# adaLN modulation vectors computed as rows with the weight matrix as the moving operand, then transposed

## The edit

`ada_w` is loaded in 8 row blocks of 128 rows, each 128x3072 float32 (1536 KB) and contiguous in each row. The two vectors are now the stationary operand (128 rows, 2 columns) and `ada_w` is the moving one, 512 columns at a time: 6 matmuls for each block, which accumulate in six PSUM banks over the 8 blocks. VectorE then adds the bias (now given as two equal rows) in six additions of 2x512, and 24 small float32 matmuls against a 2x2 identity turn the rows into the layout that the later phases read. One VectorE copy brings them to SBUF.

```diff
-        wb = Rot([(ar.alloc([128, 8, 128], F32, "adaw"), Buf()) for _ in range(3)])
-        abT = ar.alloc([128, 24], F32, "abT")
+        wb = Rot([(ar.alloc([128, 3 * D], F32, "adaw"), Buf()) for _ in range(3)])
+        row = ar.alloc([2, 3 * D], F32, "modrow")
+        brow = ar.alloc([2, 3 * D], F32, "brow")
...
-        psM, bM = self.ps[0]
-        aw = Lw['ada_w'].rearrange("(k p) c -> p k c", p=128)
+        for k in range(8):
+            w, bw = wb.next()
+            s.dma('sp', w, Lw['ada_w'][k * 128:(k + 1) * 128, :], writes=[bw])
+            for cc in range(6):
+                pk, bpk = self.ps[cc]
+                s.op('pe', (lambda w=w, k=k, cc=cc, pk=pk: lambda e: e.matmul(
+                    pk[0:2, 0:512], lhsT=self.scT[:, k, :], rhs=w[:, cc * 512:(cc + 1) * 512],
+                    start=(k == 0), stop=(k == 7)))(), reads=[bw, self.b_const], writes=[bpk])
+        for cc in range(6):
+            pk, bpk = self.ps[cc]
+            s.op('dve', (lambda cc=cc, pk=pk: lambda e: e.tensor_tensor(
+                out=row[:, cc * 512:(cc + 1) * 512], in0=pk[0:2, 0:512], in1=brow[:, cc * 512:(cc + 1) * 512],
+                op=ALU.add))(), reads=[bpk, b_small], adds=[b_row])
+        psT, bpT = self.ps[6]
         for j in range(24):
-            w, bw = wb.next()
-            s.dma('sp', w, aw[:, :, j * 128:(j + 1) * 128], writes=[bw])
-            for k in range(8):
-                s.op('pe', (lambda w=w, k=k, j=j: lambda e: e.matmul(
-                    psM[:, 2 * j:2 * j + 2], lhsT=w[:, k, :], rhs=self.scT[:, k, :],
-                    start=(k == 0), stop=(k == 7)))(),
-                    reads=[bw, self.b_const], writes=[bM])
+            s.op('pe', (lambda j=j: lambda e: e.matmul(
+                psT[:, 2 * j:2 * j + 2], lhsT=row[0:2, j * 128:(j + 1) * 128], rhs=self.ident_f[0:2, 0:2],
+                start=True, stop=True))(), reads=[b_row, self.b_const], writes=[bpT])
...
-        s.op('dve', lambda e: e.tensor_tensor(
-            out=modT, in0=psM[:, 0:48].rearrange("p (j i) -> p j i", i=2),
-            in1=bc(abT.unsqueeze(2), [128, 24, 2]), op=ALU.add),
-            reads=[bM, b_small], writes=[bmod])
+        s.op('dve', lambda e: e.tensor_copy(out=modT, in_=psT[:, 0:48].rearrange("p (j i) -> p j i", i=2)),
+             reads=[bpT], writes=[bmod])
```

More of the change, by code:

```diff
@@ L297, in build @@
                 ada_w=self.din("ada_w%d" % l, [D, 3 * D]),
-                ada_bT=self.din("ada_bT%d" % l, [128, 24]),
+                ada_brow=self.din("ada_brow%d" % l, [2, 3 * D]),
                 norm_wT=self.din("norm_wT%d" % l, [128, 8]),
@@ L407, in phase_mod @@
         Lw = self.L[l]
-        wb = Rot([(ar.alloc([128, 8, 128], F32, "adaw"), Buf()) for _ in range(3)])
-        abT = ar.alloc([128, 24], F32, "abT")
+        wb = Rot([(ar.alloc([128, 3 * D], F32, "adaw"), Buf()) for _ in range(3)])
+        row = ar.alloc([2, 3 * D], F32, "modrow")
+        brow = ar.alloc([2, 3 * D], F32, "brow")
         nwT = ar.alloc([128, 8], F32, "nwT")
         tmp = ar.alloc([128, 8, 2], F32, "tmpm")
-        b_small = Buf()
-        s.dma('sp', abT, Lw['ada_bT'], adds=[b_small])
+        b_small, b_row = Buf(), Buf()
@@ L414, in phase_mod @@
+        s.dma('sp', brow, Lw['ada_brow'], adds=[b_small])
         s.dma('sp', nwT, Lw['norm_wT'], adds=[b_small])
-        psM, bM = self.ps[0]
-        aw = Lw['ada_w'].rearrange("(k p) c -> p k c", p=128)
-        for j in range(24):
-            w, bw = wb.next()
-            s.dma('sp', w, aw[:, :, j * 128:(j + 1) * 128], writes=[bw])
-            for k in range(8):
-                s.op('pe', (lambda w=w, k=k, j=j: lambda e: e.matmul(
-                    psM[:, 2 * j:2 * j + 2], lhsT=w[:, k, :], rhs=self.scT[:, k, :],
-                    start=(k == 0), stop=(k == 7)))(),
-                    reads=[bw, self.b_const], writes=[bM])
+        for k in range(8):
[6 more added lines that the diff above has]
+                    start=(k == 0), stop=(k == 7)))(), reads=[bw, self.b_const], writes=[bpk])
@@ L1443, in make_core_inputs @@
         m["ada_w%d" % l] = f(inp["ada_w"][l])
-        m["ada_bT%d" % l] = f(np.asarray(inp["ada_b"][l]).reshape(24, 128).T)
+        m["ada_brow%d" % l] = f(np.broadcast_to(np.asarray(inp["ada_b"][l])[None, :], (2, 3 * D)))
         m["norm_wT%d" % l] = f(np.asarray(inp["norm_w"][l]).reshape(8, 128).T)
```

## What the kernel has to compute

```python
def hybrid_layer(x, ctx, c, c_ctx, norm_w, ada_w, ada_b, w_in, ...):
    shift_l, scale_l, gate_l = jnp.split(jax.nn.silu(c) @ ada_w + ada_b, 3, axis=-1)
    shift_c, scale_c, gate_c = jnp.split(jax.nn.silu(c_ctx) @ ada_w + ada_b, 3, axis=-1)
    h_l = rms_norm(x, norm_w) * (1.0 + scale_l[:, None, :]) + shift_l[:, None, :]
    h_c = rms_norm(ctx, norm_w) * (1.0 + scale_c) + shift_c
    pl = split_proj(h_l @ w_in)
    pc = split_proj(h_c @ w_in)
    ...            # four mixers, then the output projection
    x = x + gate_l[:, None, :] * y_l
```

## The kernel as it stood

| what | value |
|---|---|
| median of three runs | 3443.86 us |
| profiled execution, its own time | 3442.65 us |
| span of its slowest core (core 1), first to last instruction | 3441.1 us |
| spans of all cores | 3402.4 to 3441.1 us |
| TensorE matmul busy, share of span | 2392.4 us (70%) |
| VectorE / ScalarE / GpSimd busy | 49% / 48% / 34% |
| mean granted TensorE clock, by core | 0.717 to 0.726 |
| line 421 (`phase_mod` matmuls), busy | 164.1 us, 768 matmuls |
| line 427 (bias addition at a phase's end), 128x48 float32 | 0.21 us each |
| line 1247, VectorE addition from PSUM, 128x512 float32 | 692 ns each |
| first transfer of `ada_w` issued / first of `wp` issued | 3.39 us / 183.65 us |

### One profiled run, no edit

The page is one execution under the profiler, slowest core; times in us unless marked ns, Lnnn a source line. Parts: engine busy times, 40 slices in busy tenths (PEclk is TensorE's granted clock), DMA queues, the critical chain, the costliest instruction groups (busy, mean ns, idle before and its releaser), DMA issues.

```text
span 3441.1 us, 60991 instructions; the slowest of 8 cores (3402.4 to 3441.1 us)
## 1 busy us (share of the span) xinstructions
PE 2392.4 (70%) x15324; PEld 1415.6 (41%) x15324; DVE 1697.7 (49%) x5281; ACT 1653.8 (48%) x3521; POOL 1162.3 (34%) x1902
## 2 busy tenths in 40 slices
PE   8929888855938738437591988886594865742689
PEld 8914444423525524215340444443352542421544
DVE  0014565644726548657331456555373645764722
ACT  0026666634736546435122766664473645543521
POOL 0012343440026546750312134435003654675001
PEclk9999999975555555556796999998555555555677
DMA  5563233323040030022696232322304012004188
GB/s 148 142 197 82 84 97 100 90 67 102 17 124 14 22 96 2 13 83 64 216 304 233 76 95 88 109 73 78 113 17 125 11 55 61 5 13 115 58 256 249
DMA packets 225482, 335.06 MB, mean 97 GB/s; under 512 B 31026, under 2 KB 168180, under 8 KB 219060
## 3 DMA queue, kind: packets, MB, share of 16 engines
q1 hardware_dynamic: 199444, 239.50, 23.9%
q0 software_dynamic: 25696, 91.65, 8.2%
HBM read 222.16 MB, written 108.93 MB: 96 GB/s over the span
## 4 chain that ended last, share of the span: by engine, by line
PE 53%; DMA 13%; ACT 11%; issue 8%; DVE 7%; POOL 5%; SPq 1%; ACTq 0%; DVEq 0%; POOLq 0%
PE psb L577 17%; PE psb L779 9%; PE psb L1244 6%; PE psb L421 5%; PE psb L808 5%; ACT arena L569 3%; DMA arena<-Ymix 2%; DMA arena<-wp 2%; PE psb L561 2%; SPq L152 1%; ACT arena L786 1%; DVE arena L798 1%; DMA arena<-Gs 1%; ACT arena L583 1%; PE psb L605 1%
## 5 line engine op out<-in xcount | busy, mean ns | idle before, releaser
L577 PE MATMUL psb<-arena 128*128 128x512 bf16 x3264 | 748.1, 387 | 90.4 <-ACT arena L583 90.4
L786 ACT ACTIVATE arena<-psb 128x512 bf16<-128x512 f32 (+1 forms) x888 | 456.1, 601 | 215.5 <-PE psb L779 214.7
L577 PEld LDWEIGHTS psb<-arena 128*128 128x128 bf16 x3264 | 320.7, 99 | 491.5 <-issue 149.2
L798 POOL TENSOR_TENSOR arena<-arena 128x128 bf16<-128x128 bf16 x624 | 256.3, 430 | 582.9 <-ACT arena L786 447.8
L779 PE MATMUL psb<-arena 64*128 64x256 bf16 x1760 | 385.3, 413 | 62.0 <-DMA arena<-CT 34.9
L798 DVE TENSOR_TENSOR arena<-arena 128x128 bf16<-128x128 bf16 x1120 | 262.1, 257 | 228.9 <-ACT arena L786 173.9
L808 PE MATMUL psb<-arena 128*128 128x65 bf16 x3056 | 240.2, 241 | 190.0 <-ACT arena L786 108.0
L808 PEld LDWEIGHTS psb<-arena 128*128 128x128 bf16 x3056 | 179.2, 125 | 308.7 <-issue 304.5
L779 PEld LDWEIGHTS psb<-arena 64*128 64x128 bf16 x1760 | 202.0, 135 | 158.0 <-issue 62.7
L1244 PE MATMUL psb<-arena 128*128 128x512 bf16 x1056 | 263.6, 408 | 0.0
L569 ACT ACTIVATE arena<-psb,arena 128x128 bf16<-128x128 f32 x544 | 240.8, 455 | 38.1
(11 more groups left out here) (158 smaller groups left out, 4226.6 us busy)
## 6 DMA issues: line engine op xcount, KB each, us to landing
arena<-xin SPq DMA_DIRECT2D x68, 512.0 KB, 5.4
arena<-X SPq DMA_DIRECT2D x66, 512.0 KB, 5.9
arena<-wp SPq DMA_DIRECT2D x16, 1552.0 KB, 8.8
arena<-ada_w SPq DMA_DIRECT2D x48, 512.0 KB, 4.7
X<-arena POOLq DMA_DIRECT2D x34, 512.0 KB, 7.1
arena<-Ymix SPq DMA_DIRECT2D x66, 256.0 KB, 7.2
Gs<-arena POOLq DMA_DIRECT2D x16, 1024.0 KB, 5.3
arena<-Gs SPq DMA_DIRECT2D x64, 256.0 KB, 5.3
```

Of the source, the lines that this page charges most:

```text
L577: s.op('pe', (lambda pm=pm, k=k, c=c: lambda e: e.matmul(pm[:, 0:512], lhsT=h_t[:, k, :], rhs=Wb[:, k, c * 512:(c + 1) * 512], start=(k == ...
L786: s.op('act', (lambda bk=bk, pt=pt, ncol=ncol: lambda e: e.activation(out=pt[:, 0:ncol], in_=bk[:, 0:ncol], func=AF.Exp))(), reads=[bbk], ...
L798: s.op(eng, (lambda pt=pt, c0=c0, typ=typ: lambda e: e.tensor_tensor(out=pt[:, c0:c0 + 128], in0=pt[:, c0:c0 + 128], in1=mtile(h, typ), op ...
```

## Forecast, written ahead of the run

TensorE and transfers, side by side, bound each modulation body at 42 to 45 us; with landing and tail a layer is near 59 us, both 122 us with the first 3.4, saving 62 us: 3384 us, range 3352 to 3430 us.

## Timing with the edit

Faster: a run takes 1.5% less time than it did.

The kernel after the change takes 3383.55 us (median of ten runs, 3379.38 to 3425.88), the kernel before 3439.79 us beside it (ten runs). The ratio is 0.9854, with a 95% interval of 0.9827 to 0.9880: 1.5% faster, about 50 us by the ratio. In some executions, whatever the kernel, the cores of one die show a lower granted clock and the time is some per cent longer; the ratios here leave these out, the medians do not, and the two medians lie 56 us apart.

A forecast was written before the change was run, and what follows sets the result against it.

The forecast's parts named there:

- Where the old time comes from: Two modulation phases at the start: 384 matmuls, 82.06 us in each, 0.214 us apiece, paid for loading 128x128 float32 weights.
- the first layer keeps clock 1.00 at its projection: After the modulation phases: the second layer's clock falls from 1.00 to 0.81 after a phase without matmuls, the first keeps 1.00.
- The new body: Main matmuls of each modulation layer: 42 us of matmuls beside 41 to 44 us of transfers, so 42 to 45 us.
- The landing of the first large block: In front of each modulation body: waiting for the first large block takes 8.8 us, against 6 before.
- The tail: Behind each modulation body: one exposed addition 0.7 us, 24 weight loads at 0.214 us (5.1 us), about 1 us of copies.
- The sum: Both modulation layers: near 59 us each, 122 us with the first 3.4 us; 184 - 122 = 62 us goes, 1.8%.
- the starting value: Length of the old modulation stretch, to layer 0's first weight transfer at 183.65 us, entered as 184 us.
- The way to a loss: Modulation phases: TensorE at half clock while waiting for large blocks; matmuls 1.7 us each, two phases about 195 us, kernel 3455 us.

## Afterwards

### Why the time came out near the prediction, on a wrong reading of the kernel before

The main cause of the 1.5% is TensorE's clock in the two phases that compute the modulation, together with transfers that can follow it. Before, each layer's 192 float32 matmuls with two moving columns took 82.06 us in 384 instructions of 0.214 us, which is the price at half clock (1.2 GHz). After, on the slowest core, 48 matmuls of 512 moving columns take 44.2 us: 96 instructions of 0.429 us at full clock (2.4 GHz), 41 us in all, and about 3 us more for the first seven, which still ran at half. At full clock both forms need nearly the same: 384 x 0.112 = 43 us and 96 x 0.429 = 41 us. The proof is the old form (weights stationary, two columns moving) right behind 20 wide matmuls (bf16, 512 moving columns): the same instruction took 0.112 us at clock 1.00 and 0.213 us at 0.50. And with two wide matmuls set behind each old one, the clock rose and stayed up to the end of the body, and the period fell from 1.09 to 0.57 us. As means of the eight cores the bodies (the stretches of main matmuls) lost 77.3 us in both layers, the waits for first blocks gained 6.2 us, the tails (bias additions, transposes and copies behind each body) 16.9 us, and 54.2 us were left.

The Trainium skill, "TensorE: Matmul & The Clock Gate", Part 1 (The HAM clock gate), says that the throttled state is the default and that activity releases it. The traces agree, with an addition: an engine shown as busy all the time is not enough. The phases before had TensorE busy without a gap (384 instructions in 82.06 us) and did not get the full clock; with two wide matmuls behind each narrow one it came, with one behind every second it did not.

Point by point:

- Where the old time comes from. The prediction said that the load of a 128x128 float32 weight is paid, at 0.214 us per matmul, at full clock, in four passes of 0.053 us. The load is what is paid, but 0.214 us is one of two instructions of a matmul, and at half clock. Two errors of a factor of two cancelled, so the figure looked consistent. This was the step that failed: what was written as work taken away was half clock taken away. The forecast did not suffer, because the old 82.06 us entered it as measured and not as explained. For the new form it took the full clock for granted, and that this held was luck: nothing in the reasons given says why the clock should be up.
- That the first layer keeps clock 1.00 at its projection. That was read from a column that shows 1.00 ahead of the first record. The clock was at half there, and the durations say so: 48 matmuls of 512 columns took 12.70 us at the start of the first projection in the kernel before and 10.36 us later. After the change they took 12.15 us, so nothing was lost there.
- The new body. 42 to 45 us was said, from 0.87 us a matmul and 283 to 304 GB/s; 44.2 us was measured on the slowest core and 43.4 as a mean, at 0.86 us a matmul. Right, the four passes too (0.215 us for bf16, 0.86 us for float32), though four times the 0.226 us that the prediction read for bf16 are 0.90 and not 0.87. TensorE set this length and did not wait for transfers. The start at half clock took the slack.
- The landing of the first large block. 8.8 us was said, 8.45 and 8.72 us were measured. Right.
- The tail. 6.8 us a layer was said: 0.7 for an addition, 5.1 for 24 loads, 1 for copies. Additions were right (0.69 us). The transposes took 9.0 us on the slowest core. They are 48 instructions, not 24, and at full clock these would take 48 x 0.112 = 5.4 us, near the 5.1 said: the two errors cancel here as well. The excess comes from the clock, which falls under them: 0.112 us each ahead of the fall, 0.213 us behind it, where 34 of the 48 ran. This is the mis-sized term, 4 us of the 4.7 us a layer by which the tail was short. The handovers between engines and the issue of the next small transfers, about 1 us, were left out too. The whole tail was 11.7 and 11.3 us on this core. On most cores the clock fell later and the transposes took 6.3 to 7.2 us; the mean tail was 10.0 us.
- The sum. 62 us was to go; 54 us went in the two phases as a mean of the cores, and 50 us by the ratio of the whole kernel (56 by the medians). The direction was right, and so was the place (the two bodies), but not the reason. Of the missing 8 us, 6 are the tails, 3.2 us a layer too long as a mean, and 2 are the starting value: 184 us was that of a slow core, the mean was 182.0.
- The way to a loss. It let the changed kernel fall to half clock while it waits for blocks. It is at half clock at the start of each body, for 3 to 6 us, and under the transposes, but not through the body.

That the operand roles and the transfers work together was not seen. With the roles swapped and the transfers left as 24 blocks of 512 KB, the kernel took 3406.71 us, ratio 0.9927: TensorE had the full clock for most of the body and waited for transfers at 201 GB/s. With the 8 large blocks and the old roles, the ratio was 1.0001, since TensorE at half clock was slower than either transfer. Neither part alone gives the 1.5%. With half of the new matmuls left out, the bodies became 6 us a layer shorter and the transfers then set them, but the tails grew by 3.6 us a layer, half of it because more of the transposes ran at half clock.

### What to carry to other kernels

Before a stretch with many small matmuls is costed, divide the duration of one instruction by what the same kind takes where the clock is known, and count instructions against matmuls in the code: half clock and two instructions per float32 matmul hide each other. A busy TensorE that mostly loads weights may sit at half clock, so making the large operand the moving one can pay even when the cycles stay the same; it pays only as far as the transfers keep up, so change both together. Small transposes behind such a phase run in a falling clock and are safest priced at half (here 7 to 36 of 48 ran there). And a column for the clock that shows full speed ahead of a trace's first record says nothing: the durations do.

### What the runs showed of the hardware that was not expected

- A float32 load of 128 columns goes by the granted clock: 0.112 us at 1.00, 0.213 us at 0.50, the same for 128 rows and for 2. The Trainium skill, "TensorE: Matmul & The Clock Gate", LDWEIGHTS (loading the stationary operand), gives a load as columns/1.2 in ns, whatever the number of rows. That rows do not matter agrees with these figures. For 128 columns the formula gives an estimate of 107 ns; the load at full clock is near it, the one at half clock takes twice as long, and there the measurement decides.
- Continuous loads with two moving columns neither raised the clock (82.06 us at half in each layer) nor held it: behind 20 wide matmuls it was up for 6.8 us and then half for the rest of the phase.
- Leaving work out lowered the clock of what followed. With half of the main matmuls gone TensorE waited 7 to 10 us in each body, only 0 to 23 of a layer's 48 transpose instructions ran at full clock (12 to 41 with all of them), and the 48 took 8.9 and 9.8 us (means of the cores) against 7.4 and 7.8.
- Blocks of 512 KB in three buffers came at 201 GB/s when TensorE waited for them, blocks of 1536 KB in three buffers at 270 GB/s. Whether the piece size or the amount in flight makes the difference was not separated.
